# A two-layer transformer block in float32: group norm and eight modulation blocks moved into the recurrence

### What is the reference?

```python
def even_mixer(h_ctx, h_lat, w_in, ..., w_out, cos, sin, ctx_out):     # layer 0; layer 1 is fourier_mixer
    p_ctx, p_lat = h_ctx @ w_in, h_lat @ w_in
    ...
    s0 = zeros((B, H_A, 64, 64))
    for d, rev in enumerate((False, True)):
        s_c, y_c = wkv7_scan(s0, rc, dec_c, k_c, vc, -kkc, kkc * a_c, rev)
        _, y_l = wkv7_scan(s_c, rl, dec_l, k_l, vl, -kkl, kkl * a_l, rev)
        ...
    ya_l = rwkv7_finish(ys_l[0] + ys_l[1], ...)
    ...   # and softmax attention yb_l
    out_lat = concatenate([ya_l, yb_l], -1) @ w_out

def rwkv7_finish(y, r, v, k_dirs, g, ln_g, ln_b, r_k):
    mu = mean(y, -1);  var = mean(square(y - mu), -1)             # over the 64 columns of a head
    yn = ((y - mu) * rsqrt(var + LNX_EPS)).reshape(...) * ln_g + ln_b
    bonus = (sum(r * kb * r_k, -1) * v).reshape(...)
    return (yn + bonus) * g

for l in range(DEPTH):                                            # DEPTH 2, D 2048, 256 + 256 tokens, all float32
    m_lat = s_lat @ mod_w[l] + mod_b[l]                           # mod_w[l]: 2048 x 12288
    sh1, sc1, gt1, sh2, sc2, gt2 = split(m_lat, 6)
    h_lat = rms_norm(x, norm_mix[l]) * (1 + sc1) + sh1
    ...
    x = x + gt1 * y_lat
    x = x + gt2 * moe_ffn(rms_norm(x, norm_ffn[l]) * (1 + sc2) + sh2, ...)   # 16 experts, top 2
```

### Which lines change?

Pair 0 of the input projection has no modulation blocks beside it; pairs 1 to 6 keep four each. In the attention stage six tiles of the ten keep a block. The last eight blocks are computed in the recurrence, one quarter in each of the 32 steps, between the products that give u and those that form the state, through a ring of three 1 MB slots that SyncE loads. The records of the next rounds, that SyncE loaded, are now loaded by ScalarE's queue, in step 0. The group norm of a round's heads runs during the next round's steps; the last round's is left to the stage after. That stage loads x behind four tiles of w_out in place of fourteen, and takes the parts of its first two tiles that are ready ahead of the modulation columns. The two halves of y are put in one PSUM bank for each pair, and its two kinds of products are issued together.

```diff
@@ -62,6 +62,8 @@
...
+MODS_IN = MOD_FIRST + 4 * (MOD_PAIRS - 1)
+RECUR_MODS = 8
...
@@ -339,22 +341,23 @@
...
-                        mod_load(hp * 4 + (MOD_FIRST + 1 + j))
+                        mod_load(hp * 4 + (MOD_FIRST - 3 + j))
...
-                            mod_load(hp * 4 + (MOD_FIRST + 4))
+                            mod_load(hp * 4 + MOD_FIRST)
...
+            pair(0, mods=False)
             mod_load(MOD_FIRST)
-            with sp.Fori(0, MOD_PAIRS) as hp:
+            with sp.Fori(1, MOD_PAIRS) as hp:
...
-                mod_load(MOD_FIRST + 4 * MOD_PAIRS + 1 + n)
+                mod_load(MODS_IN + 1 + n)
...
             record_out(sp, HP - 1, b.rec_last, b.tri_last)
...
@@ -557,7 +560,7 @@
...
-                m = hp * 4 + MOD_FIRST
+                m = hp * 4 + (MOD_FIRST - 4)
...
@@ -589,7 +592,7 @@
...
-            pair(0, True)
+            pair(0, True, mods=False)
...
@@ -946,9 +949,8 @@
...
-    FIRST = MOD_FIRST + 4 * MOD_PAIRS + EARLY_TILES
-    LEFT = 2 * MOD_BLOCKS - FIRST
-    assert LEFT == 12 - EARLY_TILES
+    FIRST = MODS_IN + EARLY_TILES
+    LEFT = 2 * MOD_BLOCKS - RECUR_MODS - FIRST
...
@@ -968,8 +970,8 @@
...
-            for n in range(LEFT):
-                if n:
+            for n in range(12 - EARLY_TILES):
+                if 0 < n < LEFT:
...
@@ -1027,7 +1029,8 @@
...
-                mod_slots(n - EARLY_TILES)
+                if n - EARLY_TILES < LEFT:
+                    mod_slots(n - EARLY_TILES)
...
@@ -1054,7 +1057,7 @@
...
-            pe.wait_ge(mod_evac, 2 * MOD_BLOCKS)
+            pe.wait_ge(mod_evac, FIRST + LEFT)
...
@@ -1220,8 +1224,21 @@
...
+    mr = b.sb("mod_ring_rc", [P, 3, SLOT], st)
...
+    bonus = b.sb("bonus_rc", [P, 2, 2, T], st)
...
-    p_y = [b.ps(f"p_y{g}", [P, 2, NB], st) for g in range(2)]
+    p_y = [b.ps(f"p_y{g}", [P, NB], st) for g in range(2)]
+    p_mod = b.ps("p_mod_rc", [P, NB], st)
+    p_n = b.ps("p_norm_rc", [P, NB], st)
+    MOD_AT = 2 * MOD_BLOCKS - RECUR_MODS
...
@@ -1278,9 +1295,20 @@
...
-            for n, s in ROUNDS[1:]:
-                for g in range(2):
-                    load_record(sp, n, s, g)
+            def mod_quarter(n):
+                wait(sp, mod_used, n - 2)
+                sp.dma_start(mr[:, n % 3, :], d["mod_w"][MOD_AT + n // 4, n % 4]).then_inc(mod_full[n % 3], 16)
+
+            for n in range(3):
+                mod_quarter(n)
+            for rd in range(4):
+                if rd:
+                    wait(sp, gated, rd - 1)
+                    sp.dma_start(bonus[:].rearrange("p h two t -> p h (two t)"),
+                                 d["rec"][2 * rd - 2:2 * rd, :, BONUS_AT:REC_LEN].rearrange("h p n -> p h n")
+                                 ).then_inc(bonus_in, 16)
+                for n in range(rd * 8 + 3, min(rd * 8 + 11, 32)):
+                    mod_quarter(n)
...
@@ -1392,17 +1420,22 @@
...
-                        pe.matmul(p_y[g][rows, dr, 0:C], UV[:, g, i % 2, dr, rows],
+                        pe.matmul(p_y[g][rows, dr * C:(dr + 1) * C], UV[:, g, i % 2, dr, rows],
...
-
-            def form_y_state(n, s, i, g):
-                for dr in range(2):
-                    c = chunk(i, dr)
...
-                        mm = pe.matmul(p_y[g][rows, dr, 0:C], H[rows, g, i % 2, dr, :],
+                        mm = pe.matmul(p_y[g][rows, dr * C:(dr + 1) * C], H[rows, g, i % 2, dr, :],
...
+
+            def mod_quarter(n):
+                if n % 4 == 0:
+                    wait(pe, mod_evac, n // 4)
+                pe.wait_ge(mod_full[n % 3], 16 * (n // 3 + 1))
+                for k in range(4):
+                    mm = pe.matmul(p_mod[32 * k:32 * k + 32, :], b.scol[:, 4 * (n % 4) + k, :],
+                                   mr[:, n % 3, k * NB:(k + 1) * NB], start=n % 4 == 0, stop=n % 4 == 3)
+                mm.then_inc(mod_used, 1)
...
@@ -1411,14 +1444,40 @@
...
+                rd = n * 2 + s
+                if rd:
+                    wait(pe, sd_ready, rd - 1)
+                    pe.matmul(p_n[:], b.blk[:], y2[:, (rd - 1) * NB:rd * NB], start=True, stop=True
+                              ).then_inc(mean_ready, 1)
...
-                    forms = (form_w, form_u, form_state) + ((form_y_inner, form_y_state) if i >= 4 else ())
-                    for f in forms:
+                    for g in range(2):
+                        form_w(n, s, i, g)
+                    for g in range(2):
+                        form_u(n, s, i, g)
+                    if rd and i == 1:
+                        pe.wait_ge(sq_ready, rd)
+                        pe.matmul(p_n[:], b.blk[:], sd2, start=True, stop=True).then_inc(var_ready, 1)
+                    mod_quarter(rd * 8 + i)
+                    for g in range(2):
+                        form_state(n, s, i, g)
+                    if i >= 4:
...
-                            f(n, s, i, g)
+                            form_y(n, s, i, g)
...
+            def mod_out(blk):
+                act.wait_ge(mod_used, 4 * blk + 4)
+                wait(act, b.mod_stored_rc, 16 * blk)
+                act.activation(mst[:], p_mod[:], ACT.Copy).then_inc(mod_evac, 1)
+
+            def mod_store(blk):
+                m = MOD_AT + blk
+                act.wait_ge(mod_evac, blk + 1)
+                act.dma_start(d["modp"][0, :, m * NB:(m + 1) * NB], mst[0:P:32, :]).then_inc(b.mod_stored_rc, 16)
+
+            for g in range(2):
+                load_record(act, *ROUNDS[1], g)
...
@@ -1440,12 +1499,63 @@
...
+                    if rd and i == 0:
+                        act.wait_ge(cent, rd)
+                        act.activation(sd2, y2[:, (rd - 1) * NB:rd * NB], ACT.Square).then_inc(sq_ready, 1)
+                    if rd and i == 2:
+                        act.wait_ge(var_ready, rd)
+                        act.activation(sd2, p_n[:], ACT.Sqrt, scale=1.0 / C, bias=b.eps[:, 2:3]).then_inc(sd_ready, 1)
+                    if i in (3, 7):
+                        mod_out(rd * 2 + i // 4)
+                    if i == 4 or i == 0 and rd:
+                        mod_store(rd * 2 + (0 if i else -1))
+                    if i == 0 and 0 < rd < 3:
+                        for g in range(2):
+                            load_record(act, *ROUNDS[rd + 1], g)
...
+            mod_store(RECUR_MODS - 1)
...
+            own = Count(dve, own_dve)
+
+            def link(ins):
+                own.inc(ins)
+                own.wait()
+
+            def norm_part(i, q):
+
+
+                if i == 0:
+                    dve.wait_ge(mean_ready, q + 1)
+                    yq = y2[:, q * NB:(q + 1) * NB]
+                    dve.scalar_tensor_tensor(yq, p_n[:], -1.0 / C, yq, ALU.mult, ALU.add).then_inc(cent, 1)
+                elif i in (3, 4):
+                    dve.wait_ge(sd_ready, q + 1)
+                    half = sd[:, i - 3, :]
+                    own.inc(dve.reciprocal(half, half))
+                elif i == 5:
+                    own.wait()
+                    for j in range(2):
+                        h = 2 * q + j
+                        own.inc(dve.scalar_tensor_tensor(sd[:, j, :], sd[:, j, :], b.par[:, LN_G, h:h + 1],
+                                                         y2[:, h * T:(h + 1) * T], ALU.mult, ALU.mult))
+                elif i == 6:
+                    own.wait()
+                    dve.wait_ge(bonus_in, 16 * (q + 1))
+                    for j in range(2):
+                        h = 2 * q + j
+                        own.inc(dve.scalar_tensor_tensor(sd[:, j, :], sd[:, j, :], b.par[:, LN_B, h:h + 1],
+                                                         bonus[:, j, 0, :], ALU.add, ALU.add))
+                elif i == 7:
+                    own.wait()
+                    for j in range(2):
+                        own.inc(dve.tensor_tensor(b.mixT[:, 2 * q + j, :], sd[:, j, :], bonus[:, j, 1, :], ALU.mult))
+                    own.wait()
+                    dve.sem_inc(gated, 1)
+
...
@@ -1459,6 +1569,8 @@
...
+                    if rd:
+                        norm_part(i, rd - 1)
...
@@ -1569,22 +1681,21 @@
...
-    def quarter(flat, q):
-
-        return flat[:, q * NB:(q + 1) * NB]
+    yq = y2[:, 3 * NB:4 * NB]
...
+            sp.wait_ge(b.mod_stored_rc, 16 * RECUR_MODS)
...
-            for ot in range(SLOTS):
+            for ot in range(4):
...
-            for ot in range(SLOTS, KT):
+            for ot in range(4, KT):
...
@@ -1612,23 +1723,22 @@
...
         def _(act):
             act.dma_start(bg[:].rearrange("p h two t -> p h (two t)"),
...
-                act.wait_ge(cent, q + 1)
-                act.activation(quarter(sd2, q), quarter(y2, q), ACT.Square).then_inc(sq_ready, 1)
...
-                act.wait_ge(var_ready, q + 1)
-                act.activation(quarter(sd2, q), p_n[:, q, :], ACT.Sqrt, scale=1.0 / C, bias=b.eps[:, 2:3]
...
+                          d["rec"][HP - 2:HP, :, BONUS_AT:REC_LEN].rearrange("h p n -> p h n")).then_inc(bg_in, 16)
+            act.wait_ge(cent, 1)
```

(92 more changed lines are left out.)

12 lines of the change are left out of this document (3 added, 9 removed).

### What did one profiled run look like?

How to read it: one execution, slowest core, us unless ns; L and a number is a source line. 1 busy time by engine, 2 the same in 40 slices (tenths; PEclk the granted TensorE clock), 3 DMA queues, 4 the chain that set the end, 5 groups by cost and what they waited for, 6 DMA issues and landing times. The chain is left out here.

```text
span 2474.7 us, 31930 instructions
## 1 busy us (share of the span) xinstructions
PE 2201.8 (89%) x12624; PEld 1189.7 (48%) x12624; DVE 878.6 (36%) x1843; ACT 447.1 (18%) x891; POOL 229.4 (9%) x443
## 2 busy tenths in 40 slices
PE   5599999988898886777898999999979899999996
PEld 1143444433434454555785444444468744444433
DVE  2014444477776973336112222222321212222212
ACT  2022222222221114332002111111020111111100
POOL 1101333222220001221000000000000000000000
PEclk9699999999898989787899999999989999999998
DMA  9768999988567994435535999999924379999995
GB/s 341 327 241 338 376 354 354 359 345 333 219 233 280 401 353 150 138 138 223 213 136 238 421 421 421 421 421 421 421 117 143 119 320 421 421 421 420 422 421 211
DMA packets 131503, 771.82 MB, mean 312 GB/s; under 512 B 35120, under 2 KB 41248, under 8 KB 44848
## 3 DMA queue, kind: packets, MB, share of 16 engines
q1 hardware_dynamic: 104176, 725.70, 72.5%
q0 software_dynamic: 8528, 34.62, 4.0%
q10 hardware_dynamic: 18672, 9.72, 1.6%
HBM read 727.18 MB, written 42.80 MB: 311 GB/s over the span
## 5 line engine op out<-in xcount | busy, mean ns | idle before, releaser
L1919 PE MATMUL p_gu<-ring,hg 128*64 128x512 f32 x2048 | 447.4, 594 | 4.1 <-DMA ring<-in_experts 4.0
L487 PE MATMUL p_in<-arena 128*128 128x512 f32 (+1 forms) x896 | 352.5, 541 | 9.4 <-DVE rkv L783 6.6
L1919 PEld LDWEIGHTS p_gu<-ring,hg 128*64 128x64 f32 x2048 | 144.7, 137 | 283.9 <-issue 283.7
L487 PEld LDWEIGHTS p_in<-arena 128*128 128x128 f32 x896 | 166.6, 193 | 202.6 <-issue 189.3
L1940 PE MATMUL p_d<-ring,uT 128*64 128x512 f32 x1024 | 226.6, 595 | 1.9 <-ACT uT L2004 1.9
L454 PE MATMUL p_mod<-arena,scol 128*32 128x512 f32 x1216 | 173.7, 657 | 53.2 <-DMA arena<-in_mod_w 29.3
L2134 DVE TENSOR_TENSOR act_g<-act_g,p_gu 64x512 f32<-64x512 f32 x32 | 22.1, 692 | 449.5 <-ACT act_g L2017 449.5
L1956 PE MATMUL p_x<-comb,mixT 128*128 128x256 f32 x512 | 127.6, 392 | 12.2 <-DVE x L2120 5.9
L1940 PEld LDWEIGHTS p_d<-ring,uT 128*64 128x64 f32 x1024 | 71.9, 137 | 137.8 <-issue 134.0
L1895 PEld LDWEIGHTS p_x<-mixT,htok 128*128 128x128 f32 x1024 | 120.1, 196 | 13.7 <-issue 11.4
L1895 PE MATMUL p_x<-mixT,htok 128*128 128x128 f32 x1024 | 123.1, 282 | 2.1 <-DVE mixT L2098 2.1
(11 more groups left out here) (348 smaller groups left out, 2195.3 us busy)
## 6 DMA issues: line engine op xcount, KB each, us to landing
ring<-in_experts SPq DMA_DIRECT2D x384, 1024.0 KB, 18.0
arena<-in_mod_w SPq DMA_DIRECT2D x192, 1024.0 KB, 8.1
arena<-in_w_in SPq DMA_DIRECT2D x38, 1024.0 KB, 7.4
ring<-in_w_out SPq DMA_DIRECT2D x16, 1024.0 KB, 25.0
ring<-in_f_out SPq DMA_DIRECT2D x16, 1024.0 KB, 27.2
scratch_rec<-rec POOLq DMA_DIRECT2D x7, 2180.0 KB, 13.7
arena<-scratch_rec SPq DMA_DIRECT2D x4, 3592.0 KB, 13.3
rec_rc<-scratch_rec SPq DMA_DIRECT2D x4, 3592.0 KB, 16.9
```

The source lines that it names most:

```text
L487: mm = pe.matmul(p_in[:, bank, 0:cols.stop - cols.start], wring[:, slot, k * P:(k + 1) * P], hT[:, k, cols], start=k == 0, stop=k == KT - 1)
L1919: mm = pe.matmul(p_gu[side * C:side * C + C, j % 2, :], hg[:, (j // 2) % 2, k, (j % 2) * CAP:(j % 2 + 1) * CAP], w[side][:, kk * NB:(kk + ...
```

### What were the times without the change?

| what | value |
|---|---|
| median of three runs | 2476.34 us (2473.51 to 2477.11) |
| profiled execution: its time, its span | 2476.41 us, 2474.7 us |
| TensorE, VectorE, ScalarE, GpSimd busy | 89%, 36%, 18%, 9% of the span |
| pair 0 (about 146 to 213 us): TensorE busy | 60.2 us of 67 |
| attention tiles (755 to 900 us): DMA share | 0.81, 1.00, 0.90 in three stretches |
| recurrence (963 to 1139 us): TensorE busy | 29.8, 31.3, 32.8 us of 46 in three rounds, 31.9 of 38 in the last |
| granted TensorE clock in these four rounds | 0.81, 0.78, 0.74, 0.82 of full speed |
| group norm and first w_out tiles (1139 to 1192 us) | TensorE busy 31.4 us of 53 |

### What was predicted before the run?

TensorE was taken as busy nearly throughout, with each stage having its own limit. Savings of 45 us and recurrence costs of 50 us gave 2476 - 45 + 50 = 2481 us; predicted 2480, between 2455 and 2503.

### What happened to the run time?

Run time went up by 1.3%.

The kernel after the change takes 2506.89 us (median of four runs, 2503.49 to 2510.39) against 2475.28 us before: a ratio of 1.0128, with a 95% interval of 1.011 to 1.0145. It is 31.6 us slower. The profiled execution has a span of 2508.8 us against 2474.7.

A forecast was written before the change was run, and what follows sets the result against it.

The forecast's parts named there:

- Held ScalarE: Recurrence: records issued just ahead of the inverse loads add 9 us in rounds 1 and 2, little in round 0; 17 us.
- the shared queue: Recurrence: records lying in the inverse loads' queue hold them up; priced from eight such loads taking about 20 us on SyncE's.
- The rest of the recurrence: Recurrence: each quarter costs 0.65 us beyond idle time in 32 steps, more at lower clock; 33 us with the norm's matmuls.
- VectorE's part of the group norm: Recurrence: the norm's vector work fits in VectorE's idle time; no added time counted.
- Pair 0: Pair 0: losing four modulation blocks saves 16.4 us of TensorE and some weight waits; about 18 us go.
- Attention: Attention: VectorE's inversions set the pace; the 6.4 us wait for query scales goes with four missing blocks, saving 7 us.
- start of the w_out stage: After the recurrence: with x early and a quarter of the norm, first two tiles and columns end 20 us sooner.

### Why the prediction missed

The main cause of the slowdown is that ScalarE is held while it issues the inverse loads of the next round: 75.1 us in three stretches, called holds here, where it was 31.6. The rest of the recurrence grew by 26.7 us, and 38.5 us saved in other stages did not pay for the two.

**Held ScalarE, forecast +17 us, measured +43.5.** This is the step that failed, and it was mis-sized. The forecast said that records issued just ahead of the inverse loads would add 9 us to the hold in rounds 1 and 2 and little in round 0. The size of that part came out about right: with the records issued early instead, the holds fell by 17.2 us, from 75.1 to 57.9, and the kernel took 2491.3 us in place of 2506.9; in the kernel before, late records alone added 15.6 us of hold. In part this was luck, for the 9.4 us it started from was a row that showed five of the seven loads, and all seven took 10.9 us. What it left out, without a reason, were the 32 MB of modulation weights that now stream during the stage. With 29 of the 32 MB left out, on top of the early records, the holds fell by another 26.7 us to 31.2, and the kernel took 2467.3 us. With both undone the holds are in all as long as before: 3.8 us longer in round 0, where three quarters are still loaded, and 2.3 and 1.8 us shorter in the other two, where the inverse loads come some 2 us later behind the records.

As far as these runs show, a hold lasts until the DMA engines have worked through most of what was asked of them. In rounds 1 and 2, from the issue of the records to the end of the hold, it took 22 to 25 us in the kernel before and in every run without modulation loads there, whether the records were early or late, and 31 to 34 us in every kernel with these loads. The DMA engines are full in the holds before (share 1.00 to 1.04) and after (0.93 to 1.09) alike, so a byte that runs beside the inverses, or is still in flight when they are issued, is time for ScalarE. The forecast had no term for the modulation loads, neither here nor for TensorE, which in round 0 waited 9.9 us for the first two quarters, the second wait, of 6.3 us, while ScalarE was held.

I also had the reason half wrong. The forecast took the shared queue as the cause and read its price from SyncE's loads before the stage. But with the records on SyncE's queue, early in the round, the holds were 62.3 us in all and the time 2491.9, and on ScalarE's queue, equally early, 57.9 us and 2491.3; the difference between the two sums is all in round 0. Among early records the line they stood in did not count, and on one and the same queue a start about 10 us earlier took 17.2 us off. Late records on SyncE's queue were not tried. The Trainium skill, in "DMA: Bandwidth & Descriptors", section "Queues, rings and completion order", says that each DMA engine goes round between the queues that have work, a packet at a time, and that SyncE and ScalarE each have one ring on the same 16 engines. The traces agree, for large loads on either queue held back the small ones on ScalarE's by about as much: in rounds 1 and 2 the holds were 19.1 and 18.8 us with the early records on SyncE's queue, and 19.7 and 18.4 with them on ScalarE's own.

**The rest of the recurrence, forecast +33 us, measured +26.7.** In one of the later steps of a round, at the upper clock level, TensorE starts the state products 1.66 us after those of u, against 1.12 before: 0.54 us for a quarter that takes 1.00 us, where I had 0.65. The y products behind them, which the change issues in one sequence for both kinds and puts in one PSUM bank, put the next step's start 2.3 us behind the state products, against 1.8 before. I had not forecast this; it was read from the two traces and not tried alone. In round 0 the first quarter's weights came 3.6 us after TensorE wanted them, which the forecast had not either. VectorE's part of the group norm did fit into its idle time: in the last round TensorE's longest wait for the state from VectorE was 0.3 us, as before. How the 26.7 us divide between quarters, norm and y products stays open: when the quarters alone were taken away, the granted clock in the last round was 0.63 in place of 1.00, and the kernel took 2482.1 us in place of 2467.3.

**Pair 0, forecast -18 us, measured -11.8.** Pair 0 itself got 21.8 us shorter (67.0 to 45.2), more than I had said. But SyncE queues pair 1's modulation weights behind pair 0's tiles, so they are first asked for at 189.1 us, and pair 1 took 8.3 us longer (69.0 to 77.3). The forecast had no term for pair 1. Of the 8.3 us the trace shows 3.5 as TensorE's wait for these weights; the rest was not traced. The stretch ahead of pair 0 was 2.6 us shorter, and between the last pair's low-rank load and attention 3.5 us were lost, which I did not trace.

**Attention, forecast -7 us, measured -7.9; start of the w_out stage, forecast -20 us, measured -18.8.** Both held, and for the reasons given: VectorE's inversions set the pace of attention and ended 12.2 us earlier, about as much as the stage's own start (11.8), while its 6.4 us wait behind them went. In the w_out stage the wait of 14.5 us for x went, and three quarters of the norm.

**The sum.** The errors of 26.5 us in the holds and of 6.2 in pair 0, less the 6.3 that the rest of the recurrence stayed below its forecast, make 26.4 us; the other stages add 2.6, and the profiled kernels differ by 34.1 us where 5 were forecast. The range allowed 23 us upward. The range had been set by how sure I was of each term, and had no room for a cost that no term named.

### What carries over to other kernels?

Before a stream of loads is moved into a stage that looks idle on DMA, look for an engine there that computes and also issues many small transfers: in this kernel it paid for the bytes that shared the DMA engines with them. Start large transfers as early as their buffers allow, so that they are gone when the small ones come. When an experiment takes TensorE work away, read its granted clock before the difference is called the price of that work.

### What did the runs show of the hardware?

The granted clock can turn the sign of a change. In the recurrence before, TensorE was granted 0.74 to 0.82 of full speed in the four rounds; with the modulation quarters between the small products, early records and three quarters loaded, 0.80 to 1.00, and with the quarters on TensorE taken out of that kernel again, 0.63 to 0.66. In the last round, at 1.00 against 0.63, the kernel with more matmuls was the faster by 7 us. But the clock is not set by a round's instructions alone: the last round of the kernel before was granted 0.82 and took 38 us, and the same instructions, in the kernel before with late records, 1.00 and 35 us. During a hold, with no matmul running, the clock fell from 1.00 to 0.50. The Trainium skill, in "TensorE: Matmul & The Clock Gate", section "Part 1: The HAM clock gate", says that the array runs at half its clock when it has been idle, and the trace agrees on that. Why the busy rounds without quarters stay near 0.65, with TensorE busy for 45.4 of 51 us, is open; the kernel before, with similar small products and no quarters either, was granted more.

The time to issue a load depends on what else is in flight: in rounds 1 and 2, seven inverse loads of 128 KB took 5.9 to 10.9 us to issue with early records and no modulation loads, 18 to 21 us with either late records or modulation loads, and 27 to 28 us with both.
